# Gated DeltaNet stage of a diffusion backbone: two passes over four heads become four passes over two heads

## The chip, the cores and the metric

The program runs on the 8 cores of one Trainium2 chip. All cores run the same instructions on their own data; there is no exchange between them. The time is the device time of the slowest core, in microseconds.

## The reference, cut to what matters

One inference step of a backbone with four layers, for 16 context sequences of 256 tokens and 4 latent sequences of 2048 tokens. Layers 0 and 2 hold, beside a windowed attention, a bidirectional chunked gated DeltaNet with 4 heads of 128 channels. The part that the change touches, for one direction:

```python
gc = jnp.cumsum(g, axis=-1)
decay = jnp.where(tril, jnp.exp(gc[..., :, None] - gc[..., None, :]), 0.0)
kb = k * beta[..., None]
lower = jnp.where(strict, einsum('bhncd,bhnsd->bhncs', kb, k) * decay, 0.0)
sol = triangular_solve(lower + eye, [v * beta, kb * exp(gc)])   # -> u, w
qk = jnp.where(tril, einsum('bhncd,bhnsd->bhncs', q, k) * decay, 0.0)
def step(S, xs):                       # one chunk after the other
    v_new = ui - wi @ S
    o = (qi * exp(gi)) @ S + qki @ v_new
    S = S * exp(glast) + (ki * exp(glast - gi)).T @ v_new
```

Heads and directions do not depend on each other; the chunks of one head and direction do, through the state S. The reference's chunks have 64 tokens, the kernel's 128; the result is the same function.

## The kernel before, in words

Each core keeps the activations of 2048 tokens in SBUF, transposed (channels on partitions). A layer is a row of phases, and each phase ends in a barrier over all engines. In the even layers the phases are norm, two input projections, windowed attention, the DeltaNet passes (`gdn`), their combination, the output projection, norm and MLP. q, k, v of the DeltaNet lie in DRAM as bf16 and are loaded chunk by chunk.

`gdn_pass` is a generator that walks the 16 chunks (steps) of 128 tokens in one direction for all four heads. Most of its operations are on 128 x 512 tiles: four heads side by side, one PSUM bank. It yields at fixed points. `run_interleaved` takes one part (from yield to yield) of each generator in turn, so that all passes stand at the same point, and **what one part issues to an engine stands in that engine's queue ahead of what the next pass's part issues**. Every engine works its queue strictly in that order. Dependencies are semaphores kept by `Prog.op`; an engine waits for its own earlier instruction too where it reads or overwrites what that wrote (TensorE excepted). PSUM banks (`PB`, `excl=True`) are taken in rotation by `psum()`, and a second engine reads a bank only after the first reader has ended.

The parts of a step, by the names used below:

- **Start** (L1021 to 1036): loads of the next chunk, transposes of k and v with one ScalarE copy (`KVTM`), a small matmul with its copy `GCOL`, and the product `A` = tri * g on VectorE.
- **Decay** (L1038 to 1050): the cumulative sum as a matmul with ones, then, per head, `A` = max(sum - GCOL, 0) on VectorE; exp of `A` and of the sum (`EGB`) on ScalarE; `DC0` on VectorE; two small exps on ScalarE; `NBc`, `BEc` and the 512-wide `Bm` on VectorE.
- **Mask** (L1052 to 1060): k k^T and q k^T on TensorE; four 512-wide VectorE operations that make `Bm` and `A`.
- **Flip** (L1062 to 1069): transposes of `Bm` and `A`, copies to `Pc` and `QKTb`, the first `Gc`, and `QET` on GpSimd.
- **Loop** (L1071 to 1086): six rounds, each in two parts. First `Pc`*`Qc` (copied to `Qc` by ScalarE) and `Qc`*`Pc` (copied to `Pc` by VectorE), then `Qc`*`Gc` (added to `Gc` by VectorE). All are fp32 matmuls of 128 x 128, four heads to a group.
- **Close** (L1087 to 1124, four parts): `TB` (VectorE) and `TBE` (GpSimd), two groups of matmuls, copies `U` and `WT`; in every second step a multiplication of the state by a flag; the product with the state, `VN` (VectorE), `VN2` (GpSimd); the output `OST` and its store; the new state `S` per head (VectorE), `Sb` (ScalarE).

Of the kernel before, what the change touches and what calls it, by code (L numbers as in the profile page):

```python
# [197 lines left out]
def build_program(debug=False):  # L198
# [756 lines left out]
    def gdn_pass(l, i, dr, Ao_dst):  # L955
# [15 lines left out]
        KVTM = sb("KVTM", [128, 2, 4, 128], BF16); kvtmB = Buf()  # L971
# [24 lines left out]
        P.dma("sp", out=S[0][:], in_=s0_d[i, dr].rearrange("h k v -> k h v"), w=[sB[0]])  # L996
        cp("dve", Sb[0][:], S[0][:], [sB[0]], [sbB[0]])

        def loads(step):
# [3 lines left out]
            P.dma("sp", out=QTt[b][:], in_=Aq_d[:, :, ns].rearrange("h d t -> d h t"), w=[qtB[b]])
            P.dma("sp", out=KTt[b][:], in_=Ak_d[:, :, ns].rearrange("h d t -> d h t"), w=[ktB[b]])
            P.dma("sp", out=VTt[b][:], in_=Av_d[:, :, ns].rearrange("h d t -> d h t"), w=[vtB[b]])
# [11 lines left out]
        for step in range(NT):  # L1017
# [15 lines left out]
            pg, pgb_ = psum()
            mm(pg[:, 0:4], tri, GG[:, n, d4], True, True, [cB, bgB], [pgb_])
            cp("dve", GCOL, pg[:, 0:4], [pgb_], [smB])
            tt("dve", A[:], bcm(tri, 4), bcl(GG[:, n, d4], 128), ALU.mult, [cB, bgB], [aB])
# [3 lines left out]
            for h in range(4):  # L1040
# [3 lines left out]
            act(EGB[0][:].rearrange("p a b -> p (a b)"), pgc[:], AF.Exp, [pgcb], [egbB[0]])  # L1044
            tt("dve", DC0, v4(pgc[:])[:, :, last], GCOL, ALU.subtract, [pgcb, smB], [smB])
# [64 lines left out]
            act(OST[0][:], v4(po[:]), AF.Copy, [pob], [ostB[0]])  # L1110
            P.dma("sp", out=Ao_dst[:, :, ns].rearrange("h d t -> d h t"), in_=OST[0][:], r=[ostB[0]], w=[Buf()])
            pds, pdsb = psum()
            hmm(pds, pdsb, lambda h: KTM[:, h, :], lambda h: VN2[0][:, h, :], [kvtmB, vn2B[0]])
# [4 lines left out]
            act(Sb[0][:], S[0][:], AF.Copy, [sB[0]], [sbB[0]])
            if step % 2 == 1:
                seg = n // 2  # L1120
                k2 = 0
# [329 lines left out]
```

How the kernel before makes its waits and increments, by code:

```python
    def _wait(self, eng, need):  # L54
        for k, v in need.items():
            if k == eng and eng == "pe":
                continue
            if self.seen[eng].get(k, 0) < v:
                self.E[eng].wait_ge(self.semh[k], v)
                self.glob += 1
                self.seen[eng][k] = v
# [29 lines left out]
    def op(self, eng, fn, r=(), w=()):  # L91
        need = {}
        self._deps(r, w, need, eng)
        self._wait(eng, need)
        ins = fn(self.E[eng])
        self.glob += 1
        self.cnt[eng] += 1
        ins.then_inc(self.semh[eng], 1)
        self._mark(r, w, (eng, self.cnt[eng]))
        self.nins += 1
# [1 line left out]
    def dma(self, q, out, in_, r=(), w=(), **kw):  # L102
        i = self.dq_next[q]
        self.dq_next[q] = (i + 1) % len(self.dq[q])
        key = self.dq[q][i]
        need = {}
        self._deps(r, w, need)
        if self.cnt[key]:
            need[key] = max(need.get(key, 0), self.cnt[key])
        self._wait(q, need)
        ins = self.E[q].dma_start(out=out, in_=in_, **kw)
        self.glob += 1
        self.cnt[key] += 16
        ins.then_inc(self.semh[key], 16)
        self._mark(r, w, (key, self.cnt[key]))
        self.nins += 1
```

## Time and profile before

| | value |
|---|---|
| median of 4 runs | 8241.47 us (8177.47 to 8463.24) |
| the profiled execution | 8274.67 us |
| its span, core 4, the slowest | 8273.1 us, mean granted TensorE clock 0.821 |
| the other cores | 8147.8 to 8240.7 us |
| TensorE busy, matmul | 5740.6 us, 69% |
| TensorE weight load | 3289.3 us, 40% |
| VectorE | 2830.9 us, 34% |
| ScalarE | 3174.8 us, 38% |
| GpSimd | 1295.8 us, 16% |
| the chain that ended last | TensorE 61%, ScalarE 11%, VectorE 9%, DMA 9%, issue 7%, GpSimd 2% |

The busy shares are means over stages of very different kinds. The change touches only the two `gdn` stages, so the views that count are those of these stages alone: windows (busy time in a stretch) and the timeline (every instruction in order, with what its engine waited for).

### The profile page before, as it was taken

To read this page: it belongs to the slowest core of one execution; us is meant where nothing else is said; L and a number is where in the kernel's file an instruction comes from. 1 tells how busy PE (TensorE), PEld (TensorE's weight loads), DVE (VectorE), ACT (ScalarE), POOL (GpSimd) and SP (SyncE) were. 2 spreads that over 40 slices of the span, in tenths; PEclk is the share of its full clock that TensorE was granted. 3 is DMA by queue.
4 is the path that set the end of the run, shared out by engine and by line. 5 is a ranking of instruction groups with operands and counts; after the bars stand their busy time and mean duration, and the time that the engine had idled before them with its cause. 6 is when DMAs were issued, how large, how long until landed. Compare 5 with 4: busy or idle time off the path is not lost.

```text
span 8273.1 us, 102990 instructions; the slowest of 8 cores (8147.8 to 8273.1 us)
## 1 busy us (share of the span) xinstructions
PE 5740.6 (69%) x31321; PEld 3289.3 (40%) x31656; DVE 2830.9 (34%) x4563; ACT 3174.8 (38%) x5265; POOL 1295.8 (16%) x1401
## 2 busy tenths in 40 slices
PE   1364677772799559979935557777539976699797
PEld 1132566762344223334412236667414432333343
DVE  1241355552334320033433225555423333100443
ACT  2734333332211439941165243333221133498212
POOL 0011111112133110013300211111112212000131
PEclk8687788886899769989967778888768877799897
DMA  6021011003223030003310200110122211200112
GB/s 134 21 65 40 23 31 25 23 25 82 46 54 62 23 87 1 1 19 64 62 31 34 71 21 23 32 25 23 46 72 49 55 33 38 70 1 1 31 32 62
DMA packets 314563, 338.32 MB, mean 41 GB/s; under 512 B 147888, under 2 KB 255408, under 8 KB 312368
## 3 DMA queue, kind: packets, MB, share of 16 engines
q0 software_dynamic: 52432, 151.08, 10.3%
q1 hardware_dynamic: 261600, 180.62, 7.2%
q8 instruction: 276, 4.52, 0.2%
q14 instruction: 255, 2.09, 0.1%
HBM read 382.04 MB, written 96.47 MB: 58 GB/s over the span
## 4 chain that ended last, share of the span: by engine, by line
PE 61%; ACT 11%; DVE 9%; DMA 9%; issue 7%; POOL 2%; SPq 1%; DVEq 0%; ACTq 0%; POOLq 0%; another core or an unknown queue 0%
PE ps L304 59%; DMA WS<-wts 4%; ACT L310 2%; PE ps L307 2%; ACT HT L310 2%; DVE CVt L322 1%; DVE BA L319 1%; ACT SQ L310 1%; DMA OB<-Ao 1%; DVE BB L313 1%; DMA QZ<-Qs 1%; POOL PTb L313 1%; ACT RSh L310 1%; ACT R0h L310 1%; ACT RC L310 1%
## 5 line engine op out<-in xcount | busy, mean ns | idle before, releaser
L304 PE MATMUL ps<-HT,WS 128*128 128x512 bf16 x5885 | 1451.8, 408 | 297.4 <-DMA WS<-wts 286.8
L322 DVE SCALAR_TENSOR_TENSOR XT<-ps,MOD,XT 128x512 f32<-128x512 f32 x1152 | 863.3, 751 | 1409.4 <-PE ps L304 1337.8
L304 PEld LDWEIGHTS ps<-HT,WS 128*128 128x128 bf16 x6016 | 620.5, 104 | 1117.7 <-issue 608.5
L310 ACT ACTIVATE PT<-ps,CST 128x512 bf16<-128x512 f32 x1280 | 828.1, 687 | 175.3 <-PE ps L304 173.9
L310 ACT ACTIVATE RLa<-ps 128x512 bf16<-128x512 f32 x256 | 152.9, 597 | 1299.1 <-PE ps L304 1268.3
L111 POOL DMA_DIRECT2D WS<-wts x276 | 149.4, 548 | 2696.8 <-ACT HT L310 1537.7
L304 PE MATMUL ps<-PT,onesb 128*128 128x512 bf16 x1276 | 501.4, 393 | 14.4 <-DVE QZ L313 5.1
L310 ACT ACTIVATE Qc<-ps 128x512 f32<-128x512 f32 x384 | 229.4, 597 | 733.9 <-PE ps L304 733.9
L304 PE MATMUL ps<-H1b,WS 128*128 128x512 bf16 x1990 | 476.5, 396 | 3.7
L304 PE MATMUL ps<-H1a,WS 128*128 128x512 bf16 x2013 | 477.3, 395 | 2.1
L304 PE MATMUL ps<-QZ,KT 128*128 128x512 bf16 (+1 forms) x1208 | 445.0, 368 | 0.1
L304 PE MATMUL ps<-Qc,Pc 128*128 128x128 f32 x3072 | 430.8, 288 | 0.0
L304 PEld LDWEIGHTS ps<-Qc,Pc 128*128 128x128 f32 x3072 | 403.1, 206 | 0.0
L313 DVE TENSOR_TENSOR QZ<-ps,RC 128x512 bf16<-128x512 f32 x64 | 44.3, 692 | 1014.2 <-ACT RC L310 957.4
L304 PE MATMUL ps<-Gc,Qc 128*128 128x128 f32 x3072 | 377.1, 276 | 3.4
L304 PE MATMUL ps<-PT,V 128*128 128x512 bf16 x968 | 366.6, 379 | 1.8 <-ACT PT L310 0.2
L304 PEld LDWEIGHTS ps<-Gc,Qc 128*128 128x128 f32 x3072 | 358.4, 192 | 8.8 <-issue 8.8
L304 PE MATMUL ps<-Pc,Qc 128*128 128x128 f32 x2560 | 357.7, 285 | 0.0
L325 DVE COPY Pc<-ps 128x512 f32<-128x512 f32 x320 | 221.2, 691 | 396.9 <-PE ps L304 396.9
L304 PEld LDWEIGHTS ps<-Pc,Qc 128*128 128x128 f32 x2560 | 332.8, 203 | 0.0
L307 PE MATMUL ps<-CST,BB 128*128 128x128 f32 x256 | 69.6, 427 | 369.4 <-DVE BB L313 369.4
L304 PE MATMUL ps<-SQh,onesb 128*128 128x512 bf16 x124 | 61.2, 518 | 371.2 <-ACT SQh L310 368.8
(206 smaller groups left out, 8480.3 us busy)
## 6 DMA issues: line engine op xcount, KB each, us to landing
WS<-wts POOLq DMA_DIRECT2D x276, 512.0 KB, 7.1
QZ<-Qs SPq DMA_DIRECT2D x24, 512.0 KB, 3.5
XT<-xT SPq DMA_DIRECT2D x8, 1024.0 KB, 21.2
QTt<-Aq SPq DMA_DIRECT2D x64, 128.0 KB, 2.8
KTt<-Ak SPq DMA_DIRECT2D x64, 128.0 KB, 3.0
VTt<-Av SPq DMA_DIRECT2D x64, 128.0 KB, 2.9
Ao<-OST SPq DMA_DIRECT2D x32, 256.0 KB, 2.3
Aof<-OST SPq DMA_DIRECT2D x32, 256.0 KB, 2.5
```

Source lines behind the costliest of these rows:

```text
L111: ins = self.E[q].dma_start(out=out, in_=in_, **kw)
L304: P.op("pe", lambda e: e.matmul(out, lhsT=lhsT, rhs=rhs, start=start, stop=stop), r, w)
L307: P.op("pe", lambda e: e.transpose(out=out, in_=in_, identity=ident), r, w)
L310: P.op("act", lambda e: e.activation(out=out, in_=in_, func=func, **kw), r, w)
L313: P.op(eng, lambda e: e.tensor_tensor(out=out, in0=in0, in1=in1, op=op), r, w)
L319: P.op(eng, lambda e: e.tensor_scalar(out=out, in0=in0, scalar1=s1, scalar2=s2, op0=op0, op1=op1), r, w)
L322: P.op("dve", lambda e: e.scalar_tensor_tensor(out=out, in0=in0, scalar=scalar, in1=in1, op0=op0, op1=op1), r, w)
L325: P.op(eng, lambda e: e.tensor_copy(out=out, in_=in_), r, w)
```

## The change

`gdn_pass` gets a first head `h0` and a number of heads `H`. Every tile and every operation that was 4 heads wide becomes `H` heads wide. `run_interleaved` is given four generators instead of two: backward and forward for heads 0 and 1, backward and forward for heads 2 and 3. `gdn_pass` now takes its PSUM banks from all eight, where `psum()` had seven. Nothing moves inside a pass; the order of its operations and its yields stay.

```diff
-    def gdn_pass(l, i, dr, Ao_dst):
+    def gdn_pass(l, i, dr, Ao_dst, h0=0, H=4):
...
-        d4 = slice(dr * 4, dr * 4 + 4)
+        d4 = slice(dr * 4 + h0, dr * 4 + h0 + H)
+        hsl = slice(h0, h0 + H)
+        HW = H * 128
+        PSG = (0, 1, 2, 3, 4, 5, 6, 7)
+
+        def vH(pt_):
+            return pt_[:, 0:HW].rearrange("p (a b) -> p a b", b=128)
...
-            ts_ = [sb(name, [128, 4, 128], dt) for _ in range(nb)]
+            ts_ = [sb(name, [128, H, 128], dt) for _ in range(nb)]
...
-            P.dma("sp", out=QTt[b][:], in_=Aq_d[:, :, ns].rearrange("h d t -> d h t"), w=[qtB[b]])
+            P.dma("sp", out=QTt[b][:], in_=Aq_d[hsl, :, ns].rearrange("h d t -> d h t"), w=[qtB[b]])
...
-            for h in range(4):
+            for h in range(H):
                 mm(pt[:, h * 128:(h + 1) * 128], lf(h), rf(h), start, stop, r, [pb])
...
-            pgc, pgcb = psum()
-            mm(pgc[:], onesf, A[:].rearrange("p a b -> p (a b)"), True, True, [cB, aB], [pgcb])
-            for h in range(4):
+            pgc, pgcb = psum(PSG)
+            mm(pgc[:, 0:HW], onesf, A[:].rearrange("p a b -> p (a b)"), True, True, [cB, aB], [pgcb])
+            for h in range(H):
...
-                tt("dve", Gc[nx][:], Gc[cur][:], v4(pc3[:]), ALU.add, [gcB[cur], pc3b], [gcB[nx]])
+                tt("dve", Gc[nx][:], Gc[cur][:], vH(pc3), ALU.add, [gcB[cur], pc3b], [gcB[nx]])
...
-                    run_interleaved([gdn_pass(l, i, 1, Ao_d), gdn_pass(l, i, 0, Aof_d)])
+                    run_interleaved([gdn_pass(l, i, 1, Ao_d, 0, 2), gdn_pass(l, i, 0, Aof_d, 0, 2),
+                                     gdn_pass(l, i, 1, Ao_d, 2, 2), gdn_pass(l, i, 0, Aof_d, 2, 2)])
```

## Rows read from the trace of the kernel before

**Rows 1.** Windows: from:to, length, busy us (x instructions) by engine, clock, DMA share, GB/s

```profile
1124.70:1157.76 33.06, 32.94 (x274) 32.59 (x273) 15.40 (x23) 8.19 (x14) 0.00 (x0) 0.94 0.01 2
...
906.00:1935.00 1029.00, 733.55 (x6016) 682.89 (x6016) 574.58 (x1054) 320.16 (x577) 123.61 (x113) 0.83 0.11 27
```

**Rows 2.** Timeline, TensorE in the loop: start, length, engine, operation, [idle before <- releaser]

```profile
1124.92 1.91 PE L304 MATMUL ps<-Qc,Pc 128*128 128x128 f32 x8
...
1137.59 1.06 PE L304 MATMUL ps<-Qc,Pc 128*128 128x128 f32 x8
...
1142.95 1.06 PE L304 MATMUL ps<-Qc,Pc 128*128 128x128 f32 x8
```

**Rows 3.** Timeline, start and decay of the first pass in one step

```profile
1167.78 0.15 DVE L325 COPY SM<-ps 128x4 f32<-128x4 f32 x1
...
1168.49 1.92 ACT L310 ACTIVATE KVTM<-ps 128x1024 bf16<-128x1024 bf16 x2
...
1169.96 1.73 DVE L319 TENSOR_SCALAR BA<-ps,SM 128x128 f32<-128x128 f32 x4 [0.41 <-PE ps L304]
...
1171.78 0.63 ACT L310 ACTIVATE BA<-BA 128x512 f32<-128x512 f32 x1 [1.36 <-DVE BA L319]
...
1172.31 0.58 ACT L310 ACTIVATE EGB<-ps 128x512 f32<-128x512 f32 x1
...
1173.06 0.16 DVE L313 TENSOR_TENSOR SM<-ps,SM 128x4 f32<-128x4 f32 x1 [1.38 <-ACT EGB L310]
...
1173.93 0.42 DVE L317 TENSOR_SCALAR SM<-BETA 128x4 f32<-128x4 f32 x1 [0.70 <-ACT SM L310]
...
1174.71 0.69 DVE L313 TENSOR_TENSOR BB<-CST,SM 128x512 f32<-128x512 f32 x1
1175.32 1.72 DVE L319 TENSOR_SCALAR BA<-ps,SM 128x128 f32<-128x128 f32 x4
```

**Rows 4.** Timeline, mask of both passes and the first matmul of the loop

```profile
1180.68 0.68 DVE L322 SCALAR_TENSOR_TENSOR BB<-BA,BB 128x512 f32<-128x512 f32 x1
1181.47 0.69 DVE L322 SCALAR_TENSOR_TENSOR BA<-BA,CST 128x512 f32<-128x512 f32 x1
...
1183.28 0.68 DVE L322 SCALAR_TENSOR_TENSOR BB<-BA,BB 128x512 f32<-128x512 f32 x1
...
1184.67 0.68 DVE L313 TENSOR_TENSOR BB<-ps,BB 128x512 f32<-128x512 f32 x1
...
1187.34 1.92 PE L304 MATMUL ps<-Qc,Pc 128*128 128x128 f32 x8
```

**Rows 5.** Timeline, end of the loop and close of the step before

```profile
1155.72 2.02 PE L304 MATMUL ps<-Gc,Qc 128*128 128x128 f32 x16
...
1157.85 0.69 DVE L313 TENSOR_TENSOR Gc<-Gc,ps 128x512 f32<-128x512 f32 x1 [0.21 <-PE ps L304]
1158.46 2.42 DVE L313 TENSOR_TENSOR TB<-Gc,BETA 128x512 bf16<-128x512 f32 x2
...
1161.97 0.69 DVE L313 TENSOR_TENSOR VN<-U,ps 128x512 bf16<-128x512 f32 x1 [1.08 <-PE ps L304]
...
1163.23 0.69 DVE L313 TENSOR_TENSOR VN<-U,ps 128x512 bf16<-128x512 f32 x1 [0.58 <-PE ps L304]
...
1164.55 3.31 DVE L322 SCALAR_TENSOR_TENSOR S<-S,EGB,ps 128x128 f32<-128x128 f32 x8 [0.63 <-PE ps L304]
```

**Rows 6.** Groups by shape, 256-wide operations of other stages: xcount | busy us, mean ns

```profile
L313 POOL TENSOR_TENSOR PTb<-PTb,MPT 128x256 bf16<-128x256 bf16 x60 | 40.0, 667 | 296.2 <-ACT PTb L310 296.2
...
L313 DVE TENSOR_TENSOR QZ<-ps,RCb 128x256 bf16<-128x256 f32 x64 | 27.2, 425 | 73.2 <-ACT RCb L310 71.8 <-ACT PTb L310 1.5
...
L310 ACT ACTIVATE RAW<-ps 128x256 f32<-128x256 f32 x32 | 12.3, 384 | 34.1 <-PE ps L307 31.8 <-PE ps L304 2.3
```

**Rows 7.** Timeline, SyncE queue: first issues of the two passes

```profile
906.13 0.39 SPq L111 DMA_DIRECT2D S<-s  x1
...
908.82 0.57 SPq L111 DMA_DIRECT2D S<-s  x1
```

More of the change, by code:

```diff
@@ L970, in gdn_pass @@
         OST, ostB = t4("OST", F32, 1)
-        KVTM = sb("KVTM", [128, 2, 4, 128], BF16); kvtmB = Buf()
+        KVTM = sb("KVTM", [128, 2, H, 128], BF16); kvtmB = Buf()
         BA, baB = t4("BA", F32)
@@ L994, in gdn_pass @@
         Bm, bB = BB[0], bbB[0]
-        P.dma("sp", out=S[0][:], in_=s0_d[i, dr].rearrange("h k v -> k h v"), w=[sB[0]])
+        P.dma("sp", out=S[0][:], in_=s0_d[i, dr, hsl].rearrange("h k v -> k h v"), w=[sB[0]])
         cp("dve", Sb[0][:], S[0][:], [sB[0]], [sbB[0]])
@@ L1002, in loads @@
             ns = slice(n * 128, (n + 1) * 128)
[L1003 to L1005 removed]
+            P.dma("sp", out=QTt[b][:], in_=Aq_d[hsl, :, ns].rearrange("h d t -> d h t"), w=[qtB[b]])
+            P.dma("sp", out=KTt[b][:], in_=Ak_d[hsl, :, ns].rearrange("h d t -> d h t"), w=[ktB[b]])
+            P.dma("sp", out=VTt[b][:], in_=Av_d[hsl, :, ns].rearrange("h d t -> d h t"), w=[vtB[b]])
         def hmm(pt, pb, lf, rf, r, start=True, stop=True):
[L1008 removed]
+            for h in range(H):
                 mm(pt[:, h * 128:(h + 1) * 128], lf(h), rf(h), start, stop, r, [pb])
         def hmm_t(pt_, pb_, src, sB_):
[L1012 removed]
+            for h in range(H):
                 tr(pt_[:, h * 128:(h + 1) * 128], src[:, h, :], identf, [sB_, cB], [pb_])
@@ L1023, in gdn_pass @@
             q_, k_, v_ = QTt[b], KTt[b], VTt[b]
-            pt, pb = psum()
+            pt, pb = psum(PSG)
             ptb = pt[:].bitcast(BF16)
-            for h in range(4):
+            for h in range(H):
                 tr(ptb[:, h * 128:(h + 1) * 128], k_[:, h, :], identb[:], [ktB[b], cB], [pb])
-            for h in range(4):
-                tr(ptb[:, 512 + h * 128:512 + (h + 1) * 128], v_[:, h, :], identb[:], [vtB[b], cB], [pb])
-            act(KVTM[:].rearrange("p a b c -> p (a b c)"), ptb[:, 0:1024], AF.Copy, [pb], [kvtmB])
+            for h in range(H):
+                tr(ptb[:, HW + h * 128:HW + (h + 1) * 128], v_[:, h, :], identb[:], [vtB[b], cB], [pb])
+            act(KVTM[:].rearrange("p a b c -> p (a b c)"), ptb[:, 0:2 * HW], AF.Copy, [pb], [kvtmB])
             KTM = KVTM[:, 0]
             VTM = KVTM[:, 1]
[L1033 to L1036, printed above, removed]
+            pg, pgb_ = psum(PSG)
+            mm(pg[:, 0:H], tri, GG[:, n, d4], True, True, [cB, bgB], [pgb_])
+            cp("dve", GCOL, pg[:, 0:H], [pgb_], [smB])
+            tt("dve", A[:], bcm(tri, H), bcl(GG[:, n, d4], 128), ALU.mult, [cB, bgB], [aB])
             yield
-            pgc, pgcb = psum()
-            mm(pgc[:], onesf, A[:].rearrange("p a b -> p (a b)"), True, True, [cB, aB], [pgcb])
-            for h in range(4):
+            pgc, pgcb = psum(PSG)
+            mm(pgc[:, 0:HW], onesf, A[:].rearrange("p a b -> p (a b)"), True, True, [cB, aB], [pgcb])
+            for h in range(H):
                 ts("dve", A[:, h, :], pgc[:, h * 128:(h + 1) * 128], GCOL[:, h:h + 1], ALU.subtract, [pgcb, smB], [aB],
@@ L1043, in gdn_pass @@
             act(A[:], A[:], AF.Exp, [aB], [aB], scale=-1.0)
-            act(EGB[0][:].rearrange("p a b -> p (a b)"), pgc[:], AF.Exp, [pgcb], [egbB[0]])
-            tt("dve", DC0, v4(pgc[:])[:, :, last], GCOL, ALU.subtract, [pgcb, smB], [smB])
+            act(EGB[0][:].rearrange("p a b -> p (a b)"), pgc[:, 0:HW], AF.Exp, [pgcb], [egbB[0]])
+            tt("dve", DC0, vH(pgc)[:, :, last], GCOL, ALU.subtract, [pgcb, smB], [smB])
             act(DCOL, DC0, AF.Exp, [smB], [smB])
@@ L1049, in gdn_pass @@
             tt("dve", BEc, BETA[:, n, d4], EGC, ALU.mult, [bgB, smB], [smB])
-            tt("dve", Bm[:], bcm(Ms, 4), bcl(NBc, 128), ALU.mult, [cB, smB], [bB])
+            tt("dve", Bm[:], bcm(Ms, H), bcl(NBc, 128), ALU.mult, [cB, smB], [bB])
             yield
-            pkk, pkkb = psum()
+            pkk, pkkb = psum(PSG)
             hmm(pkk, pkkb, lambda h: k_[:, h, :], lambda h: k_[:, h, :], [ktB[b]])
-            pqk, pqkb = psum()
+            pqk, pqkb = psum(PSG)
             hmm(pqk, pqkb, lambda h: q_[:, h, :], lambda h: k_[:, h, :], [ktB[b], qtB[b]])
             stt(Bm[:], A[:], 1.0, Bm[:], ALU.min, ALU.mult, [aB, bB], [bB])
-            stt(A[:], A[:], 1.0, bcm(Mi, 4), ALU.min, ALU.mult, [aB, cB], [aB])
-            tt("dve", Bm[:], v4(pkk[:]), Bm[:], ALU.mult, [pkkb, bB], [bB])
-            tt("dve", A[:], v4(pqk[:]), A[:], ALU.mult, [pqkb, aB], [aB])
+            stt(A[:], A[:], 1.0, bcm(Mi, H), ALU.min, ALU.mult, [aB, cB], [aB])
+            tt("dve", Bm[:], vH(pkk), Bm[:], ALU.mult, [pkkb, bB], [bB])
+            tt("dve", A[:], vH(pqk), A[:], ALU.mult, [pqkb, aB], [aB])
             act(Qc[0][:], Bm[:], AF.Copy, [bB], [qcB[0]])
             yield
-            pp, ppb = psum()
+            pp, ppb = psum(PSG)
             hmm_t(pp, ppb, Bm, bB)
-            act(Pc[0][:], v4(pp[:]), AF.Copy, [ppb], [pcB[0]])
-            tt("dve", Gc[0][:], v4(pp[:]), bcm(identf, 4), ALU.add, [ppb, cB], [gcB[0]])
-            pq2, pq2b = psum()
+            act(Pc[0][:], vH(pp), AF.Copy, [ppb], [pcB[0]])
+            tt("dve", Gc[0][:], vH(pp), bcm(identf, H), ALU.add, [ppb, cB], [gcB[0]])
+            pq2, pq2b = psum(PSG)
             hmm_t(pq2, pq2b, A, aB)
-            act(QKTb[0][:], v4(pq2[:]), AF.Copy, [pq2b], [qktbB[0]])
+            act(QKTb[0][:], vH(pq2), AF.Copy, [pq2b], [qktbB[0]])
             tt("pool", QET[0][:], q_[:], EGB[0][:], ALU.mult, [qtB[b], egbB[0]], [qetB[0]])
@@ L1089, in gdn_pass @@
             tt("pool", TBE[0][:], Gf[:], bcl(BEc, 128), ALU.mult, [gfB, smB], [tbeB[0]])
-            pu, pub = psum()
+            pu, pub = psum(PSG)
             hmm(pu, pub, lambda h: TB[0][:, h, :], lambda h: VTM[:, h, :], [tbB[0], kvtmB])
-            act(U[0][:], v4(pu[:]), AF.Copy, [pub], [uB[0]])
-            pw, pwb = psum()
+            act(U[0][:], vH(pu), AF.Copy, [pub], [uB[0]])
+            pw, pwb = psum(PSG)
             hmm(pw, pwb, lambda h: KTM[:, h, :], lambda h: TBE[0][:, h, :], [tbeB[0], kvtmB])
-            act(WT[0][:], v4(pw[:]), AF.Copy, [pwb], [wtB[0]])
+            act(WT[0][:], vH(pw), AF.Copy, [pwb], [wtB[0]])
             yield
@@ L1099, in gdn_pass @@
                 ts("dve", Sb[0][:], Sb[0][:], cc("flag"), ALU.mult, [sbB[0], cB], [sbB[0]])
-            pws, pwsb = psum()
+            pws, pwsb = psum(PSG)
             hmm(pws, pwsb, lambda h: WT[0][:, h, :], lambda h: Sb[0][:, h, :], [wtB[0], sbB[0]])
-            tt("dve", VN[0][:], U[0][:], v4(pws[:]), ALU.subtract, [uB[0], pwsb], [vnB[0]])
+            tt("dve", VN[0][:], U[0][:], vH(pws), ALU.subtract, [uB[0], pwsb], [vnB[0]])
             tt("pool", VN2[0][:], VN[0][:], bcl(DCOL, 128), ALU.mult, [vnB[0], smB], [vn2B[0]])
             yield
-            po, pob = psum()
-            for h in range(4):
+            po, pob = psum(PSG)
+            for h in range(H):
                 hs = slice(h * 128, (h + 1) * 128)
@@ L1109, in gdn_pass @@
                 mm(po[:, hs], VN[0][:, h, :], QKTb[0][:, h, :], False, True, [vnB[0], qktbB[0]], [pob])
-            act(OST[0][:], v4(po[:]), AF.Copy, [pob], [ostB[0]])
-            P.dma("sp", out=Ao_dst[:, :, ns].rearrange("h d t -> d h t"), in_=OST[0][:], r=[ostB[0]], w=[Buf()])
-            pds, pdsb = psum()
+            act(OST[0][:], vH(po), AF.Copy, [pob], [ostB[0]])
+            P.dma("sp", out=Ao_dst[hsl, :, ns].rearrange("h d t -> d h t"), in_=OST[0][:], r=[ostB[0]], w=[Buf()])
+            pds, pdsb = psum(PSG)
             hmm(pds, pdsb, lambda h: KTM[:, h, :], lambda h: VN2[0][:, h, :], [kvtmB, vn2B[0]])
             yield
-            for h in range(4):
+            for h in range(H):
                 stt(S[0][:, h, :], S[0][:, h, :], EGB[0][:, h, last:last + 1], pds[:, h * 128:(h + 1) * 128],
@@ L1122, in gdn_pass @@
                 cp("pool", SO[k2][:], S[0][:], [sB[0]], [soB[k2]])
-                P.dma("sp", out=ost_d[i, seg, dr].rearrange("h k v -> k h v"), in_=SO[k2][:], r=[soB[k2]], w=[Buf()])
+                P.dma("sp", out=ost_d[i, seg, dr, hsl].rearrange("h k v -> k h v"), in_=SO[k2][:], r=[soB[k2]], w=[Buf()])
             yield
```

12 lines of the change are left out of this document (6 added, 6 removed).

## The prediction

> **What bounds the kernel now.** I first read the windows over the whole span to find the stages. The tiles of `gdn_pass` are busy in two stretches only, 906 to 1935 us and 4897 to 5945 us. The first takes 1029 us with TensorE at 734 us, VectorE at 575 us and ScalarE at 320 us busy [rows 1]; the second is alike. So no engine fills the stage, and everything outside it is untouched. 16 steps in 1029 us are about 64 us each, and the step that I took apart ends the way its neighbours do.
>
> Then the timeline of one step. It falls into three stretches with different limits, and the reader should see that the busy shares hide this.
> - The **loop**. From 1124.70 to 1157.76 TensorE is busy for 32.9 of 33.1 us [rows 1]. One round repeats every 1142.95 - 1137.59 = 5.36 us, which is 24 fp32 matmuls (two records each) at 0.223 us with no gap [rows 2]. Its first 8 records take 1.91 us where later ones take 1.06 [rows 2]: the clock is at its lower level after the idle stretch ahead. The loop is TensorE's, and its matmuls are as many after the change.
> - From `GCOL` (1167.78) to the loop's first matmul (1187.34), **19.56 us** [rows 3, 4]: start, decay and mask. VectorE works its queue in order and sits idle inside it.
> - From the loop's last matmul (1155.72 + 2.02 = 1157.74) to the next `GCOL`, **10.04 us** [rows 5, 3]: the close, where the engines hand work to each other.
> The sum is about 62.4 us a step. So the question is what four half-wide passes do to 19.56 and to 10.04.
>
> **The price of a half-wide operation.** A VectorE operation of 512 columns takes 0.69 us and the next that needn't wait starts 0.61 us after it [rows 3]; one of 256 columns takes 0.425 us [rows 6], so I take starts 0.34 us apart. Two halves thus cost 0.68 for 0.61, or 0.16 us more in length when something waits for the end. ScalarE: 0.58 from PSUM becomes 0.38 [rows 3, 6], and 0.63 from SBUF 0.42 by the same difference. GpSimd at 256 is 0.67 us [rows 6].
> The Trainium skill ("VectorE: DVE Perf Modes", section on the TRN2 errata) says that every VectorE and ScalarE operation pays a fixed extra latency, and to tile at 512 elements or more; its fp32 formula gives 691 ns and 424 ns for the two widths. It speaks against this change, and the trace agrees (0.69 and 0.425). It prices only the operations, not the waits between them, which are the larger term here.
>
> **Start.** Before: 1169.96 - 1167.78 = 2.18 us [rows 3]. After: four times (0.07 + 0.34) = 1.64 us of VectorE. But 8 banks are now taken by 8 allocations of this part (transposes and `GCOL`, four passes each), so the first pass's cumulative sum gets the bank of its own k/v transposes and waits for the `KVTM` copy, which ScalarE does only after the last pass's `Sb` (0.5 us) and which takes 1.92 / 4, with its fixed part about 0.6 us, at half width [rows 3]. Then the matmul (about 0.75 at the low clock) and 0.2 to hand over: 2.2 us. Bounds 1.7 and 2.6. Change 0.0.
>
> **Decay**, the largest term. In a pass's part VectorE does four per-head operations (1.73), waits for two exps on ScalarE, does `DC0`, waits for two tiny exps, does `NBc`, `BEc`, `Bm`: a block repeats every 1175.32 - 1169.96 = 5.36 us [rows 3], of which 1.38 + 0.70 us is waiting. The next pass's block is queued behind, so nobody fills these waits. Halved: two per-head operations to the start of exp 0.90; exp start to start 0.32 (0.53 before); `EGB` 0.38 and 0.17 to `DC0`; `DC0` to `Bm` 1.65 as before, for it is all 4-column work (1174.71 - 1173.06); 0.34 for `Bm`. Together 3.76 us. `NBc` took 0.42, in other steps 0.17 when GpSimd's `QET` had nearly ended; the shorter `QET` may give this back, so 3.5 to 3.9, and I take 3.6. Four blocks: 14.4 us for 10.7 (2 x 5.36). Change **+3.7** (+3.3 to +4.9). The part of a block that does not shrink is paid four times instead of twice: that is the whole case against this change.
>
> **Mask and flip.** Before: a pass's four operations 1183.28 - 1180.68 = 2.60; the second waits for the first to end (0.79 instead of 0.61); the last `Bm` begins 1184.67 - 1180.68 = 3.99 after the first; the loop begins 2.67 later [rows 4], that is 0.69 for `Bm`, 0.25 to hand over and 1.74 for 8 transposes at the low clock. After: a pass is 0.52 + 3 x 0.34 = 1.54; the last `Bm` begins at 3 x 1.54 + 0.86 = 5.48; the loop follows after 0.42 + 0.25 + 0.87 = 1.54. Together 7.02 for 6.66: **+0.36**.
> The stretch then is 2.2 + 14.4 + 7.02 = 23.6 us for 19.56 (the old terms give 2.18 + 10.72 + 3.99 + 2.67): **+4.05**, with +3.2 to +5.6 by the bounds.
>
> **Loop.** Groups have two matmuls (0.447 us) instead of four. A bank comes back after 8 groups, at least 3.6 us, and a VectorE copy is done about 0.7 us after its matmul; VectorE's 8 operations of a round are 3.4 of 5.36 us. No bound moves. The wait for ScalarE's last `Qc` ahead of 1155.72 (about 0.25 us) is covered by three other passes: **-0.25**. TensorE restarts about 1 us earlier ahead of the loop because the first transposes need half as much mask work: between nothing and 1 us less at the low clock, I take **-0.2**. Against it, the doubled number of waits on TensorE could open gaps; no row has such short groups of fp32, so this is a rival.
>
> **Close.** Before, from 1157.74: `Gc` at 0.11, two `TB` to 3.14 (they run against `TBE` on GpSimd, hence 1.2 us each), a wait of 1.08, `VN` at 4.23, 0.58, `VN`, 0.63, then eight state updates from 6.81 to the next `GCOL` at 10.04 [rows 5]. After: four `TB` of 0.65 to 3.0; `pu`, `pw`, product with the state and hand-over, `VN` at 3.65, four of them by 5.1; the first `VN2` (0.67) ends at 4.95 and its product lets the state updates begin at 5.5, which still take 3.3: `GCOL` at 8.75. The waits of 2.3 us shrink to about 1.2 because the first of four passes comes early. **-1.3** (-0.3 to -2.0). The flag products of every second step are 0.2 us more in four parts, left out.
>
> **Other queues.** SyncE issues twice as many DMAs of half the size, 12 loads a step at about 0.5 us, beside 60 us of other work, one step ahead: nothing. If that cover were gone each would cost 0.5 us. Only at the stage's start is it bare: a pass's four issues take 908.82 - 906.13 = 2.7 us [rows 7], two more passes are queued, of which about 3.5 us show: +7 us in two stages.
>
> **The sum.** +4.05 - 0.25 - 0.2 - 1.3 = +2.3 us a step, 32 steps: +74, and +7: **+81 us**. On the profiled execution's 8274.7 that is 8356; this lies 33 us above the median of the runs, so I forecast 8241.5 + 81 = **8322 us**. Bounds of the terms, taken together, give +5 to +160 us.
>
> **The rivals.**
> *A, faster: the waits shrink with the width.* If a decay block really took half of 5.36, that is, if ScalarE's round trips were filled or halved, the stretch would be 2.2 + 10.7 + 7.0 = 19.9, +0.35, and the gains of close and loop would decide: -1.4 a step, and with the loop fully at the high clock from its first matmul (16 records, 1.7 us) -2.9, or -93 + 7 = -86 us: **8155 us**. It decides as soon as a half-wide block is under 2.9 us. Against it stand the 1.65 us of 4-column work, which no width changes.
> *B, slower: TensorE's groups get gaps.* The loop has 34 more group boundaries a step. Dependent VectorE operations stand 0.09 us apart beyond their length (0.79 against 0.69) [rows 4]; if TensorE paid that too, +3.1 us a step, about +98 us: **8420 us**. For it: all waits double. Against: at the boundaries of today's groups there is no gap, 24 matmuls fill 5.36 us.
> *C, the clock alone.* The four groups of transposes begin earlier and the clock may be up when the loop starts: 8 fp32 matmuls at 0.22 instead of 0.43 us save 1.6 us, and 0.4 for the last transposes, so +0.5 a step: **8265 us**. The Trainium skill ("TensorE: Matmul & The Clock Gate", Part 1) says that the slow state is the default and activity releases it. Against: nothing comes between 11 us of idleness and the transposes, before and after.
>
> **How the numbers follow.** The forecast has 0.62, A 0.15, B 0.15, C 0.08. A measurement of this kernel tells about 1% (82 us) from no change. The forecast lies on that edge: of its 0.62 I give 0.31 to slower by over 1%, 0.29 to within, 0.02 to faster. B is slower, C within, A 0.09 faster and 0.06 within: faster 0.11, within 0.43, slower 0.46. The range takes the bounds of the terms (+5 to +160), C, and half of A and of B: 8190 to 8415 us.
>
> **What would show it.** In the changed kernel's timeline: decay blocks every 3.5 to 3.9 us, four in a row; ahead of the loop TensorE idle about 4 us longer; a loop round still 5.36 us; from the loop's end to `GCOL` 8 to 9.7 us; the stage 1029 us long now at about 1100. The prediction is wrong if a half-wide block takes under 3 us, if the round grows beyond 5.5 us, or if the close does not shorten.

## The result, and the profile after

The changed kernel takes 1.0095 times the time of the kernel before, 95% interval 1.0058 to 1.0132: on the 8241.5 us of before that is +78 us (+48 to +109). The forecast was +81. The profile of the changed kernel was taken while both dies had a lower clock than before (0.782 on the core shown, for 0.821), so its 8631.6 us of span are not set against 8273.1, and what TensorE bounds was read again on a core of a second profile (`after_again`, core 2, 0.827); where a core is named below, it is for the same reason.

The windows of the changed kernel, core 1: first the loop of one step, then the whole first DeltaNet stage. Columns as in [rows 1].

```profile
1205.94:1238.50 32.56, 32.56 (x272) 32.36 (x272) 19.34 (x46) 10.47 (x29) 0.61 (x2) 0.94 0.00 1
911.22:1984.57 1073.35, 762.24 (x6144) 689.33 (x6144) 665.07 (x1852) 398.01 (x1152) 136.94 (x224) 0.81 0.10 25
```

From the first load to the combination's first load the stages take 1073.3 and 1076.1 us, on core 2 of the second profile 1075.8 and 1073.0. Before it was 1023.6 and 1023.1. VectorE's busy time rose from 575 to 665 us in the first stage, TensorE's loop stayed full. So the stages together are 102 us longer, which lies inside the interval of the whole (+48 to +109), and nothing else in the program differs. On the chip of the second profile the shortest span of any core was 8135.9 us before and 8234.1 us after, 98 us more.

One step of the changed kernel in the timeline: start, decay block of the first pass, the second pass's block, then the mask and the first loop matmul, and two rounds of the loop.

```profile
1182.57 0.15 DVE L325 COPY SM<-ps 128x2 f32<-128x2 f32 x1
...
1184.64 0.81 DVE L319 TENSOR_SCALAR BA<-ps,SM 128x128 f32<-128x128 f32 x2 [0.25 <-PE ps L304]
1185.54 0.42 ACT L310 ACTIVATE BA<-BA 128x256 f32<-128x256 f32 x1 [0.44 <-DVE BA L319]
...
1185.87 0.37 ACT L310 ACTIVATE EGB<-ps 128x256 f32<-128x256 f32 x1
...
1186.40 0.16 DVE L313 TENSOR_TENSOR SM<-ps,SM 128x2 f32<-128x2 f32 x1 [0.95 <-ACT EGB L310]
...
1187.26 0.17 DVE L317 TENSOR_SCALAR SM<-BETA 128x2 f32<-128x2 f32 x1 [0.70 <-ACT SM L310]
...
1188.14 0.80 DVE L319 TENSOR_SCALAR BA<-ps,SM 128x128 f32<-128x128 f32 x2
...
1198.62 0.42 DVE L322 SCALAR_TENSOR_TENSOR BB<-BA,BB 128x256 f32<-128x256 f32 x1
...
1204.07 0.41 DVE L313 TENSOR_TENSOR BB<-ps,BB 128x256 f32<-128x256 f32 x1
...
1205.94 1.19 PE L304 MATMUL ps<-Qc,Pc 128*128 128x128 f32 x4 [0.22 <-ACT Pc L310]
...
1213.32 0.61 PE L304 MATMUL ps<-Qc,Pc 128*128 128x128 f32 x4
...
1218.68 0.61 PE L304 MATMUL ps<-Qc,Pc 128*128 128x128 f32 x4
```

The reader is to see: a block every 3.50 us (1188.14 - 1184.64) where it was 5.36 us for twice the heads [rows 3]. The wait for `EGB` fell from 1.38 to 0.95 us with the width, the wait for the small exps stayed at 0.70, and both now occur four times a step: 6.6 us of idle VectorE for 4.2. `NBc` takes 0.17 us for 0.42. Start to loop is 1205.94 - 1182.57 = 23.37 us for 19.56; over the steps of a stage the mean is 23.5 for 19.9. The loop's round is 5.36 us as before, with groups of two matmuls and no gap.

The decay stretch of one step as a window, from the first per-head operation to the first operation of the mask (the third busy time is VectorE's): before, then after.

```profile
1169.96:1180.68 10.72, 3.44 (x18) 1.96 (x17) 5.50 (x17) 3.50 (x9) 2.31 (x2) 0.66 0.42 98
1184.64:1198.62 13.98, 2.94 (x22) 1.71 (x20) 6.12 (x24) 4.85 (x17) 2.68 (x4) 0.68 0.32 76
```

Of the 3.26 us that it grew, 0.62 us are VectorE's work (6.12 for 5.50) and 2.64 us are idle time (7.86 for 5.22).

The close, once without and once with the flag products, same kernel:

```profile
1172.16 1.95 PE L304 MATMUL ps<-Gc,Qc 128*128 128x128 f32 x16
...
1174.56 2.26 DVE L313 TENSOR_TENSOR TB<-Gc,BETA 128x256 bf16<-128x256 f32 x4
...
1177.94 1.41 DVE L313 TENSOR_TENSOR VN<-U,ps 128x256 bf16<-128x256 f32 x4 [1.13 <-PE ps L304]
...
1179.71 2.94 DVE L322 SCALAR_TENSOR_TENSOR S<-S,EGB,ps 128x128 f32<-128x128 f32 x8 [0.36 <-PE ps L304]
...
1242.52 0.34 DVE L317 TENSOR_SCALAR S<-S,CST 128x256 f32<-128x256 f32 x1
1242.79 0.72 DVE L317 TENSOR_SCALAR Sb<-Sb,CST 128x256 bf16<-128x256 bf16 x1
...
1243.65 0.27 PE L304 MATMUL ps<-Sb,WT 128*128 128x128 bf16 x2 [1.57 <-DVE Sb L317]
1244.03 0.42 DVE L313 TENSOR_TENSOR VN<-U,ps 128x256 bf16<-128x256 f32 x1 [0.53 <-PE ps L304]
1244.37 0.35 DVE L317 TENSOR_SCALAR S<-S,CST 128x256 f32<-128x256 f32 x1
```

Without flags the waits between passes in `VN` and `S` are gone (1.41 and 2.94 us in one run for 0.69 + 0.58 + 0.69 and 3.31 [rows 5]): 1182.57 - 1174.11 = 8.46 us for 10.04, and 8.11 in the median of the stage. With flags each pass is a chain: two products, a matmul that waits for them, `VN` that waits for the matmul, and the next pass's products behind it in VectorE's queue, 1244.37 - 1242.52 = 1.85 us a pass. In three of the four passes the `Sb` product also runs beside GpSimd's `VN2` and takes 0.72 us instead of 0.27, together 1.35 us. That close takes 12.93 us in the median, for 11.93.

### The profile page after: what moved, and what is told of

It is laid out like the page before. It is cut to its first block, busy times and chain, and to the rows that moved or that the text cites. A ratio compares the mean times of both kernels' runs of the same rounds, so it can differ in the third digit from the quotient of the medians.

```text
span 8631.6 us, 114289 instructions; the slowest of 8 cores (8468.2 to 8631.6 us)
## 1 busy us (share of the span) xinstructions
PE 6115.3 (71%) x31912; PEld 3375.6 (39%) x31912; DVE 3011.8 (35%) x6159; ACT 3364.5 (39%) x6417; POOL 1323.6 (15%) x1625
## 4 chain that ended last, share of the span: by engine, by line
PE 61%; ACT 12%; DVE 9%; DMA 8%; issue 7%; POOL 2%; SPq 1%; DVEq 0%; ACTq 0%; POOLq 0%
PE ps L304 60%; DMA WS<-wts 4%; ACT L310 2%; ACT HT L310 2%; DVE CVt L322 1%; DMA OB<-Ao 1%; DVE BA L319 1%; ACT SQ L310 1%; SPq L111 1%; POOL PTb L313 1%; DMA QZ<-Qs 1%; ACT RSh L310 1%; ACT R0h L310 1%; ACT PTb L310 1%; ACT RC L310 1%
## 5 line engine op out<-in xcount | busy, mean ns | idle before, releaser
L304 PE MATMUL ps<-HT,WS 128*128 128x512 bf16 x6016 | 1542.3, 423 | 267.8 <-DMA WS<-wts 264.5
L310 ACT ACTIVATE Qc<-ps 128x256 f32<-128x256 f32 x768 | 294.8, 384 | 661.9 <-PE ps L304 655.0
L304 PE MATMUL ps<-PT,onesb 128*128 128x512 bf16 x1280 | 551.5, 431 | 0.0
L304 PE MATMUL ps<-Qc,Pc 128*128 128x128 f32 x3072 | 491.1, 291 | 7.1 <-ACT Pc L310 7.1
L304 PE MATMUL ps<-QZ,KT 128*128 128x512 bf16 (+1 forms) x1208 | 491.8, 407 | 0.0
L304 PE MATMUL ps<-PT,V 128*128 128x512 bf16 x1024 | 435.5, 425 | 0.3
L304 PE MATMUL ps<-Pc,Qc 128*128 128x128 f32 x2560 | 416.7, 288 | 0.0
L325 DVE COPY Pc<-ps 128x256 f32<-128x256 f32 x640 | 271.7, 425 | 333.3 <-PE ps L304 332.7
L313 DVE TENSOR_TENSOR Gc<-Gc,ps 128x256 f32<-128x256 f32 x768 | 321.6, 421 | 79.2 <-PE ps L304 60.7
L304 PEld LDWEIGHTS ps<-H1b,WS 128*128 128x128 bf16 x2048 | 214.7, 105 | 288.3 <-issue 201.0
```

The lines of the kernel that those rows point to most:

```text
L313: P.op(eng, lambda e: e.tensor_tensor(out=out, in0=in0, in1=in1, op=op), r, w)
```

## The experiments

The measure is the length of the first and second stage, read in the timeline as above, beside the ratio where there is one.

**after_again**: the changed kernel, unchanged.

> The changed kernel once more, for a profile with an undisturbed clock. Theory: the waits inside the decay block are paid four times instead of twice (start, decay, mask and flip together 23.5 us a step for 19.9), the close without flag products is shorter (8.1 for 10.1 us), and with flag products longer (12.9 for 11.9), so both stages take about 1073 us for 1023 and the kernel is 50 to 110 us slower. Rival: part of the 1074 us of the first profile came from the lower clock, and the stages take 1055 us or less here.

Measured on core 2: stages 1075.8 and 1073.0 us, start to loop 23.5, loop 32.5, closes 8.1 and 12.9. The theory's numbers hold, and the clock explains none of it.

**after_7banks**: the eighth bank taken away.

```diff
-        PSG = (0, 1, 2, 3, 4, 5, 6, 7)
+        PSG = (0, 1, 2, 3, 4, 5, 6)
```

> Only the eighth PSUM bank is taken away from the changed kernel. Theory: the number of banks costs nothing either way, because the first pass's cumulative sum then no longer gets the bank of its own k/v transposes but of another pass's, and the loop has banks to spare: start 2.0 us, stage within 3 us of the changed kernel. Rival: the bank rotation matters, since a round takes 8 banks at once; then loop rounds grow beyond 5.36 us and each stage by 20 us or more.

Measured: stages 1083.5 and 1081.3 us, 8 longer than with eight banks; start to loop 24.4 for 23.5, loop 31.9 for 32.4. Both expectations miss: the loop does have banks to spare, but ahead of it the rotation costs 0.9 us a step. Of this 0.2 to 0.3 us lie in the start, where the fourth pass's small matmul now waits for a bank. The larger part, 0.56 us, lies between mask and loop (7.88 us for 7.32): the mask takes eight banks at once, so the fourth pass's q k^T waits until VectorE's `Bm` product of the first pass has read its own, and the first transposes stand behind it in TensorE's queue.

```profile
1185.74 0.35 PE L304 MATMUL ps<-GG,CST 128*128 128x2 f32 x2 [0.47 <-ACT KVTM L310]
...
1202.22 0.37 PE L304 MATMUL ps<-KTt,QTt 128*128 128x128 bf16 x2 [2.39 <-DVE BB L313]
```

So the eighth bank is worth about 16 us of the whole; it doesn't decide the sign.

**split_h2**, **split_h4**: two yields in the decay part, in the changed kernel and in the kernel before.

```diff
             act(EGB[0][:]..., AF.Exp, [pgcb], [egbB[0]])
+            yield
             tt("dve", DC0, ...)
             act(DCOL, DC0, AF.Exp, [smB], [smB])
             act(EGC, GCOL, AF.Exp, [smB], [smB])
+            yield
             ts("dve", NBc, BETA[:, n, d4], -1.0, ALU.mult, [bgB], [smB])
```

> Changed kernel with two more yields in the decay part, so that the exps of one pass run while VectorE does the other passes' first operations. Theory (the waits in the block are the cost): VectorE needs 0.9 + 0.2 + 0.9 us a pass, four passes about 8 us instead of 14.0, so -6 us a step, about -190 us in all against the changed kernel and -100 us against the kernel before. Rival (VectorE's fixed cost per operation is the cost, and order changes nothing): within 20 us of the changed kernel.

> The same two yields in the kernel before, with two passes over four heads. Theory: two passes cover part of each other's waits; VectorE needs 1.8 + 0.2 + 1.2 us a pass, 6.4 us for 10.7, with 1 us of waits left, so -3.5 us a step, about -110 us against the kernel before. If the two-head form is the better one once the waits are covered, split_h2 beats this; by the fixed cost of operations alone (start, decay and mask have 13 wide operations a pass) it should not, unless the close decides.

Measured, split_h2: stages 976.9 and 977.3 us, 97 less than the changed kernel; start to loop 17.45 us for 23.5, just the 6 us expected; all else as it was. VectorE in its decay:

```profile
1155.61 2.96 DVE L319 TENSOR_SCALAR BA<-ps,SM 128x128 f32<-128x128 f32 x8 [0.25 <-PE ps L304]
1158.48 0.41 DVE L313 TENSOR_TENSOR SM<-ps,SM 128x2 f32<-128x2 f32 x3
1159.52 0.16 DVE L313 TENSOR_TENSOR SM<-ps,SM 128x2 f32<-128x2 f32 x1 [0.62 <-ACT SM L310]
1159.84 0.47 DVE L317 TENSOR_SCALAR SM<-BETA 128x2 f32<-128x2 f32 x1 [0.16 <-ACT SM L310]
```

All four passes' per-head operations run as one block, and 0.8 us of waiting is left for 6.6.

split_h4, on core 0: stages 980.2 and 980.4 us; start to loop 17.4 us in the mean for 19.9, 2.5 us less where 3.5 was expected. The decay stretch of one step, split_h2 and then split_h4:

```profile
1155.61:1163.68 8.07, 2.61 (x22) 1.68 (x20) 5.98 (x25) 4.40 (x17) 2.69 (x4) 0.79 0.55 132
1094.86:1102.99 8.13, 1.57 (x18) 0.98 (x16) 5.60 (x16) 3.39 (x9) 2.32 (x2) 0.90 0.21 47
```

With the yields the decay takes 8.1 us in both forms, where it took 10.7 and 14.0 without them, and start to loop 17.4 and 17.6 us in the mean where it was 19.9 and 23.5. The yields change neither the operations nor their widths or their number. So nearly all of the difference between the two forms in this stretch goes when the waits are covered: VectorE's idle time in the decay falls from 7.86 to 2.09 us with four passes and from 5.22 to 2.53 with two. Its busy time stays larger with four passes (5.98 for 5.60), which fewer waits make up for.

**h1**: eight passes over one head. With eight passes each needs two PSUM banks at once in the close, so some state products are overwritten before they are read; the operations and their widths stay those of the program.

```diff
-                    run_interleaved([gdn_pass(l, i, 1, Ao_d, 0, 2), gdn_pass(l, i, 0, Aof_d, 0, 2),
-                                     gdn_pass(l, i, 1, Ao_d, 2, 2), gdn_pass(l, i, 0, Aof_d, 2, 2)])
+                    run_interleaved([gdn_pass(l, i, dr_, (Aof_d, Ao_d)[dr_], h_, 1)
+                                     for h_ in range(4) for dr_ in (1, 0)])
```

> Eight passes over one head each, all else as in the changed kernel. Theory (a fixed part of each decay block, 1.4 us of 4-column work and about 0.7 us of hand-over, is paid per pass): a block takes about 2.7 us, eight of them 21.7 us for 14.0 with four passes and 10.7 with two; from the first small copy to the loop 33 to 35 us for 23.5; the loop's round stays 5.36 us; a stage of 1220 to 1280 us. Rival (only the fixed 0.08 us of each wide operation counts): a block of under 2.0 us and a stage under 1150 us.

Measured: a block takes 2.67 us and the decay 21.6, as expected; start to loop 37.1 us, above the 33 to 35, since the start grew from 2.1 to 4.6 us and mask to loop from 7.3 to 10.9, more than I had allowed; closes 10.1 and 17.2; the loop 31.5; stages 1329 and 1327 us, above the range. One block and the first operation of the next:

```profile
1251.03 0.35 DVE L319 TENSOR_SCALAR BA<-ps,SM 128x128 f32<-128x128 f32 x1 [0.28 <-PE ps L304]
1252.12 0.16 DVE L313 TENSOR_TENSOR SM<-ps,SM 128x1 f32<-128x1 f32 x1 [0.74 <-ACT EGB L310]
1252.98 0.15 DVE L317 TENSOR_SCALAR SM<-BETA 128x1 f32<-128x1 f32 x1 [0.69 <-ACT SM L310]
1253.23 0.16 DVE L313 TENSOR_TENSOR SM<-BETA,SM 128x1 f32<-128x1 f32 x1
1253.50 0.29 DVE L313 TENSOR_TENSOR BB<-CST,SM 128x128 f32<-128x128 f32 x1
1253.71 0.34 DVE L319 TENSOR_SCALAR BA<-ps,SM 128x128 f32<-128x128 f32 x1
```

Blocks of 5.36, 3.50 and 2.67 us for four, two and one head lie near a line of 1.8 us and 0.9 us a head. So a further pass costs about 1.8 us whatever its width: 2 x 1.8 = 3.6 us a step for the change by this line, 14.0 - 10.7 = 3.3 us by the blocks themselves.

**flagloop_h2**: the flag products moved into the loop's third round.

```diff
             for j in range(6):
                 nx = 1 - cur
+                if j == 2 and step > 0 and step % 2 == 0:
+                    ts("dve", S[0][:], S[0][:], cc("flag"), ALU.mult, [sB[0], cB], [sB[0]])
+                    ts("dve", Sb[0][:], Sb[0][:], cc("flag"), ALU.mult, [sbB[0], cB], [sbB[0]])
...
-            if step > 0 and step % 2 == 0:
-                ts("dve", S[0][:], S[0][:], cc("flag"), ALU.mult, [sB[0], cB], [sB[0]])
-                ts("dve", Sb[0][:], Sb[0][:], cc("flag"), ALU.mult, [sbB[0], cB], [sbB[0]])
```

> The changed kernel with the two flag products of every second step moved from the close into the third round of the loop, where VectorE has 0.47 us gaps. Theory: in the close each pass's flag products, its matmul and its VN stand in a chain that the next pass's flag products follow, 4.8 us for four passes; moved, all closes take 8.1 us, the loop stays as it is: 7 x 4.8 = 34 us less in each stage, 1040 us. Rival: the loop has no room on VectorE and grows by as much.

Measured: stages 1051.4 and 1051.7 us, 23 less, not 34. The closes with flags went from 12.9 to 8.6, the loop grew from 32.4 to 32.8, the closes without flags from 8.1 to 8.5. The flags were the cause of the long closes. The lost third is not time of the products in the loop, for steps that have none are longer too. What differs there is the granted clock: the first 6 us of the loop in such a step, `after_again` on core 2 and then this run:

```profile
1271.68:1277.68 6.00, 6.00 (x40) 6.00 (x41) 3.02 (x8) 2.79 (x9) 0.00 (x0) 0.73 0.00 0
1272.69:1278.69 6.00, 6.00 (x33) 6.00 (x34) 2.52 (x6) 2.66 (x9) 0.00 (x0) 0.60 0.00 0
```

TensorE is busy throughout in both, but got 0.60 of the clock for 0.73, and in the close behind it 0.80 for 1.00. Why the clock came up later in this run is not shown.

**both_h2**: the yields and the flags together.

> The changed kernel with the two extra yields in the decay and the flag products in the loop, no stagger. The two were measured apart: 97 us a stage less by the yields (977 for 1074), 22 us less by the flag products (1052 for 1074). Theory: they add, since they lie in different stretches: 953 to 958 us a stage, 65 to 70 us below the kernel before in each. Rival: what the flag products cost in the loop grows, and less than 10 us comes on top of the yields.

Measured: stages 942.3 and 942.8 us, ratio to the kernel before 0.9616 (0.9473 to 0.9758). Closes of 8.1 throughout, loop 32.3. The stages lie below the expected 953 to 958: 34 us below split_h2, more than flagloop_h2 showed and just 7 x 4.8. Nothing grew in the loop here, and the clock was 0.70 in the first 6 us of the loop and 1.00 in the close of the same step, near the values of `after_again`.

**stag_h4_10**, **stag_h2_pair10**: half of the passes held back by 10 of the 20 parts of a step.

```diff
+        offs = (0, 10)            # (0, 0, 10, 10) with four passes
+        lag = {id(g): o for g, o in zip(gens, offs)}
         while gens:
             for g in list(gens):
+                if lag[id(g)] > 0:
+                    lag[id(g)] -= 1
+                    continue
```

> The kernel before (two passes, four heads), with the second pass held back by 10 of the 20 parts of a step, so that one pass is in its loop while the other is outside it. Theory (passes at the same point share the same bound: first VectorE with its waits, then TensorE): the 17 us that a pass spends outside the loop run beside the other's loop, a step takes about 45 us for 64 and a stage 720 to 800 us for 1023, 450 to 600 us less in all. Rival (in-order queues undo it: the loop's copies queue behind a decay block of 5.4 us, so TensorE waits there instead): a stage of 900 us or more.

> The changed kernel (four passes, two heads) with the passes of heads 2 and 3 held back by 10 parts. Theory: as with two passes, 720 to 800 us a stage; the pair in its loop covers the copies of its partner, which a single pass can't, but two decay blocks (7.0 us) stand where one of 5.4 us did. So about equal to the staggered two-pass kernel, 50 us either way. Rival (only the number of independent passes counts): 50 us or more better than the staggered two-pass kernel in each stage.

Measured: 1041.7 and 1038.5 us with two passes, 1050.5 and 1053.0 with four; ratios 1.0177 (1.0036 to 1.0318) and 1.0111 (1.0004 to 1.0218). With two passes the theory fell and the rival stands. With four the 720 to 800 us fell too, and so did its rival: the two staggered kernels are 9 to 15 us apart, about equal as expected. TensorE of stag_h4_10, one pass in its loop and the other in its decay:

```profile
1232.81 0.83 PE L304 MATMUL ps<-Pc,Qc 128*128 128x128 f32 x6
1238.84 1.09 PE L307 MATMUL ps<-CST,BB 128*128 128x128 f32 x4 [5.20 <-DVE BB L313]
1239.72 1.06 PE L307 MATMUL ps<-CST,BA 128*128 128x128 f32 x4
1240.58 1.61 PE L304 MATMUL ps<-Gc,Qc 128*128 128x128 f32 x8
```

The loop's group at 1240.58 stands in the queue behind transposes that waited 5.20 us for the other pass's decay and mask; and the `Qc` that it reads was copied on ScalarE only after the other pass's copy of `Bm`, which waited for the mask too. Here a part with several hand-overs in it (places where one engine waits for what another has made) held up the other pass on both engines.

**fine_h4**, **fine_h2**: a yield after every hand-over (36 parts), flags in the loop, an offset of 18 parts, and in fine_h2 two banks for each pass.

```diff
                 act(Qc[nx][:], ...)
+                yield
                 if j < 5:
...
             tt("pool", TBE[0][:], ...)
+            yield
             pu, pub = psum(PSG)
             hmm(pu, ...)
             act(U[0][:], ...)
+            yield
```

and the same after the per-head operations, `EGB`, `EGC`, the two mask operations, the first transposes, the first `Gc`, the product with the state, and the store of the output.

> The kernel before (two passes, four heads) with yields after every hand-over from one engine to another, so 36 parts a step for 20, the flag products in the loop's third round, and the second pass held back by 18 parts. The coarse stagger failed because a part outside the loop held several hand-overs, and the other pass's next matmuls stood behind all of them in TensorE's queue. Theory: with one hand-over in a part and one group of four fp32 matmuls (0.9 us) beside it, a pair of parts takes 1.2 to 1.4 us, a step 43 to 50 us for 64, a stage 700 to 820 us for 1023, so 400 to 600 us less than the kernel before in all. Rival (the hand-overs of both passes still stand one behind the other): a stage above 950 us.

> The same for the changed kernel: four passes of two heads, 36 parts, heads 2 and 3 held back by 18 parts, and two PSUM banks for each pass alone. Here two groups of 0.45 us of the pair in its loop and two hand-overs of its partner pair make up a round of parts. Theory: the fixed parts double, but two passes at the same point fill each other's gaps: 700 to 850 us a stage, within 60 us of fine_h4. If splitting by heads has a use, it is here: below fine_h4.

Measured: fine_h4 858.7 and 855.9 us on core 5, fine_h2 851.8 and 853.2. Both are 16 to 17% below the 1023 of before. fine_h4 lies 36 to 39 us above its range, fine_h2 2 to 3 us above its own. The first stage of fine_h2, core 0:

```profile
912.19:1764.02 851.83, 736.74 (x6144) 687.58 (x6144) 613.99 (x1852) 384.05 (x1152) 134.39 (x224) 0.92 0.13 32
```

TensorE is busy for 737 of 852 us with the clock at 0.92, for 734 of 1029 at 0.83 before [rows 1]. The fastest execution of fine_h2 took 7866.9 us, the fastest of the kernel before on that chip 8327.6 and on any 8177.5: 4 to 6% less, without an interval, since this rests on one execution of fine_h2. For fine_h4 the shortest span of a core is the better measure: on this chip it was 8148 us before, 7813 with fine_h4 and 7800 with fine_h2. So fine_h2 is 3 to 7 us a stage below fine_h4, and it differs from it in its banks too: that cutting by heads has a use here is not shown. What the offset, the finer parts and the moved flag products give apart was not run.

**warm_h2**: 24 matmuls a step for nobody, through the decay.

```diff
+            for _ in range(6):
+                mm(PSB[7][:], onesb[:], WARM[:], True, True, [cB], [PB[7]])
             pkk, pkkb = psum(PSG)
```

> The changed kernel with six bf16 matmuls of 512 columns on constants, into a bank of their own, ahead of each pass's k k^T: work for nobody, so that TensorE is busier through the decay, 24 of them a step, about 5 us at the high clock and 10 us at the low. Seven banks are left for the passes, as in after_7banks, which is the kernel to compare with. Theory (the low clock at the loop's start costs 1.6 to 2 us a step): the first rounds of the loop run at the high clock, the loop takes 30.5 us for 32.0, a stage 1055 us for 1082. Rival: the clock still falls, since the matmuls stand in four bursts 3.5 us apart, and the stage stays at 1080 us or longer.

Measured: stages 1081.1 and 1078.8, loop 31.8: as after_7banks. TensorE ahead of the loop and at its start:

```profile
1187.80 1.46 PE L304 MATMUL ps<-WARM,onesb 128*128 128x512 bf16 x6
...
1193.16 2.76 PE L304 MATMUL ps<-WARM,onesb 128*128 128x512 bf16 x6
...
1205.71 1.06 PE L304 MATMUL ps<-Qc,Pc 128*128 128x128 f32 x4
...
1208.93 0.61 PE L304 MATMUL ps<-Qc,Pc 128*128 128x128 f32 x4
```

Windows over the third burst, the stretch behind it and the fourth burst:

```profile
1187.80:1189.26 1.46, 1.46 (x9) 0.49 (x6) 0.48 (x2) 0.69 (x2) 0.09 (x1) 1.00 0.40 90
1189.26:1193.16 3.90, 0.44 (x6) 0.33 (x6) 1.53 (x6) 1.33 (x6) 1.07 (x2) 0.80 0.40 89
1193.16:1195.92 2.76, 2.76 (x8) 0.73 (x6) 1.37 (x5) 0.87 (x3) 0.18 (x1) 0.50 0.00 0
```

The first three bursts ran off together early in the decay, at the high level (1.46 us each). Then TensorE was busy for 0.44 of 3.90 us, and the fourth burst ran at the low level (2.76 us, clock 0.50). The loop's start was as slow as without the bursts: the theory fell, and the clock did fall, as the rival had it. The low clock at the loop's start was not removed, so its price stays an estimate from these rows: four groups took 1208.93 - 1205.71 = 3.2 us where four at 0.45 are 1.8, so 1.4 us a step.

## Where the prediction was right, and the step that failed

The direction, the mechanism and the largest term were right. The step that failed is the close: the flag products, left out as 0.2 us, cost 4.8 us in every close that has them. In the order of the sum:

- **Decay, the term that decides.** Forecast +3.7 us a step with blocks of 3.6; measured blocks of 3.50, so 14.0 for 10.7: +3.3. The mechanism (waits inside a part are paid once for each pass) is shown twice, by taking the waits away (split_h2, -97 us a stage) and by doubling the passes again (h1). Of the growth, a fifth is VectorE's work and the rest idle time. The Trainium skill's section on the TRN2 errata ("VectorE: DVE Perf Modes") speaks of operations that read SBUF, not of every one, as the prediction has it; the row of 0.425 us that it was set beside reads PSUM. In the changed kernel `Bm`, which reads SBUF at 256 columns, takes 0.43 us.
- **Start, mask, flip.** Forecast 2.2 + 7.02; measured 1184.64 - 1182.57 = 2.07 and 1205.94 - 1198.62 = 7.32. The loop's first group waits 0.22 us for ScalarE's `Pc`, a wait that I did not have. Start to loop +3.6 in the mean of the stage for +4.05.
- **Loop.** Round 5.36 us, no gaps: rival B is out. The 0.45 us that I took off (end wait and clock) did not come: 32.3 to 32.4 before, 32.3 to 32.6 after.
- **Close, the step that failed.** Forecast -1.3, measured 8.11 for 10.04, -1.9, in eight of 15 closes. The mis-sized term is the flag products, which I left out as 0.2 us: 1.9 us before became 4.8 after, so the other seven closes grew by 1.0 instead of falling by 1.9. That a close does not shorten was one of my own signs of being wrong, and for these seven it came. I had looked at VectorE's time only (0.34 + 0.27 us a pass) and not at the chain from the products over the matmul to `VN`, which four passes walk one after the other. Over all closes the change was -0.6 a step. flagloop_h2 and both_h2 show it: with the products moved, these closes take 8.6 and 8.1 us.
- **Start of the stage.** Forecast +7 us in two stages. From the first DMA issue to the first `GCOL` it took 7.5 and 6.1 us before, 10.2 and 8.6 after: +5.
- **Sum.** 3.6 - 0.6 and nearly nothing for the loop are about +3.1 us a step, 50 to 53 us a stage, 102 us together where the sum said 81. The whole kernel's +78 (48 to 109) agrees with both. That it lies 3 us from the forecast is luck: the errors partly cancelled (too much for the decay, too little for the flags), and the interval is 61 us wide. The stage of "about 1100 us" in my list of signs does not follow from my own sum: 1029 + 16 x 2.3 + 3.5 is 1069, and 1073 was measured.
- **Rivals A and C** (waits that shrink with the width, the clock) are out: a block takes 3.50 us, not under 2.9, since only the wait for `EGB` shrank and the 0.70 us wait kept its length; and the loop's first group still took 1.19 us for two matmuls. The idle stretch ahead of the transposes, 11 us in the prediction, is 9.5 us in the trace of before. At +0.95% the result lies on the edge between "within 1%" and "slower" where I had put it; my chances gave the slower side 0.03 more, and it came out a hair on the inner one.

## What to carry to other kernels

Where several independent chains are interleaved by hand into in-order queues, ask of each uninterrupted part how often an engine waits inside it: that wait is paid once for every chain, and more and narrower chains pay it more often. Cut the parts at the hand-overs between engines first: two such cuts gave 97 us a stage here. A stagger with coarse parts lost (1040 us); finer parts and a stagger together gave the largest gain (852 us), and what each of the two gives alone is not shown. An operation of 0.3 us that stands in a chain is priced by the chain, not by its own length.

## What the runs showed of the hardware that was not expected

- Groups of two fp32 matmuls with a semaphore wait at each boundary leave TensorE as full as groups of four (5.36 us a round both times).
- A `Sb` flag product of 128 x 256 bf16 took 0.27 us alone (14 of 56) and 0.72 us beside a GpSimd product (`VN2`, 42 of 56); in the kernel before, 128 x 512 took 0.34 and 1.13 us. Moved into the loop, where GpSimd is idle, all 56 took 0.28 us.
- Between the third and the fourth burst of warm_h2 TensorE was busy for 0.44 of 3.90 us, and the fourth ran at the low clock (2.76 for 1.46 us).
- The clock at the start of the loop is not the same from run to run: 0.60 in the first 6 us in flagloop_h2, 0.73 in after_again, with TensorE busy all the time in both.
